# Sums of x for the first norm: from four casts and eight ones-products a tile to fp32 additions on GpSimd and two products

### What does this kernel compute?

```python
def layer_norm(x, g, b):
    xf = x.astype(jnp.float32)
    mu = jnp.mean(xf, axis=-1, keepdims=True)
    var = jnp.mean(jnp.square(xf - mu), axis=-1, keepdims=True)
    y = (xf - mu) * lax.rsqrt(var + LN_EPS) * g.astype(jnp.float32) + b.astype(jnp.float32)
    return y.astype(x.dtype)

def trunk_layer(x, st_re, st_im, st_pool, st_conv, start_pos, p):
    mix, h_re, h_im, v_rows, pool_buf = token_mix(x, st_re, st_im, st_pool, start_pos, p)   # ends in merged @ p['w_o']
    x1 = layer_norm(ALPHA * x + mix, p['ln1_g'], p['ln1_b'])
    ff, conv_buf = conv_ffn(x1, st_conv, p['ffn_w_up'], p['ffn_conv_w'], p['ffn_conv_b'], p['ffn_w_down'])
    x2 = layer_norm(ALPHA * x1 + ff, p['ln2_g'], p['ln2_b'])
    ...
```

### Which lines change?

For the four tiles of 512, ScalarE no longer casts x. GpSimd instead makes three fp32 additions a tile, each of two channel groups at once (128 x 1024 values): groups 0-1 with 2-3, then with 4-5, then with 6-7. The partial sum lies in xb's own memory, seen as fp32 (xbf); the third addition writes the two remaining groups as bf16 into groups 4 and 5 of xb. PE then sums x with two products where there were eight; the eight of the squares stay. PE waits for all three additions of the tile, and so does DVE before it overwrites x. On GpSimd the additions and the casts of L1753 come in turn. The tile of 128 stays as it was.

```diff
@@ -193,6 +193,8 @@
             "gate_full", "th_done", "br_full", "mul_done", "mg_done", "prod_full", "res_done", "x_ready", "stat_full", "mean_out",
             "var_in", "rs_done", "nm_done", "id_done", "xb_done", "up_full", "y_done", "tap_done", "conv_done", "gelu_done",
             "mult_done", "cso_done", "csp_done")]
+    x_summed = nc.alloc_semaphore("x_summed")
+    xbf = mem.place("xbf", (nc.sbuf_base + 63) // 64 * 64, [128, KC, NT // 2])
     d_cps = [nc.alloc_semaphore(f"d_cps{i}") for i in range(2)]
     d_cso = [nc.alloc_semaphore(f"d_cso{i}") for i in range(2)]
     xt_names = ["w0", "w1"] + [f"y{i}" for i in range(4)]
@@ -1590,9 +1592,12 @@
                 else:
                     stat_wo()
                 pe.wait_ge(x_ready, ub + 4 * i + 4)
-                for p, r in ((p1, xb[:, :, c0:c0 + n]), (p2, sq1[i % 2][:, :, 0:n])):
-                    for dc in range(KC):
-                        x = pe.matmul(p[:, 0:n], ones_bf[:], r[:, dc], start=dc == 0, stop=dc == KC - 1)
+                if i < 4:
+                    pe.wait_ge(x_summed, 12 * l + 3 * (i + 1))
+                for p, r in ((p1, xb[:, 4:6, c0:c0 + n] if i < 4 else xb[:, :, c0:c0 + n]), (p2, sq1[i % 2][:, :, 0:n])):
+                    last = r.shape[1] - 1
+                    for dc in range(last + 1):
+                        x = pe.matmul(p[:, 0:n], ones_bf[:], r[:, dc], start=dc == 0, stop=dc == last)
                     x.then_inc(stat_full, 1)
 
             def pe_norm():
@@ -1615,7 +1620,8 @@
                         act.wait_ge(stat_full, 10 * m + 2 * (i - 1))
                     if not i and not q:
                         act.wait_ge(br_full, 120 * (l + 1))
-                    A.ok(act.copy(xb[:, 2 * q:2 * q + 2, c0:c0 + n], buf[:, :, 0:n]))
+                    if i == 4:
+                        A.ok(act.copy(xb[:, 2 * q:2 * q + 2, c0:c0 + n], buf[:, :, 0:n]))
                     A.ok(act.activation(sq1[i % 2][:, 2 * q:2 * q + 2, 0:n], buf[:, :, 0:n], AF.Square), x_ready)
 
                 def finish(i, q):
@@ -1707,6 +1713,8 @@
                     x = x1b[u][:, :, 0:n]
                     if k == 0:
                         dve.wait_ge(rs_done, 5 * m + i + 1)
+                        if i < 4:
+                            dve.wait_ge(x_summed, 12 * l + 3 * (i + 1))
                     if k % 2 == 0:
                         dve.wait_ge(x_ready, ub + u + 1)
                         tok[u] = V.ok(dve.tensor_tensor(x, x, mean1[i % 2][:, 0:n].unsqueeze(1).to_broadcast([128, 2, n]), ALU.subtract))
@@ -1745,12 +1753,38 @@
                 return after
 
             def pool_norm():
-                for u in range(20):
-                    c0, n = TILES[u // 4]
-                    q = u % 4
+                def quad(v):
+                    return v.rearrange("p a (b c) -> p a b c", b=2)
+
+                def sum_x(i, q):
+                    c = TILES[i][0]
+                    pool.wait_ge(res_done, 40 * m + 8 * i + 2 * q + 2)
+                    if not i and q == 1:
+                        pool.wait_ge(br_full, 120 * (l + 1))
+                    t = xbf[:, 0:4, c // 2:c // 2 + 256].rearrange("p (a b) c -> p a b c", a=2)
+                    G.own()
+                    G.ok(pool.tensor_tensor(t if q < 3 else quad(xb[:, 4:6, c:c + 512]), quad(x1b[4 * i][:]) if q == 1 else t,
+                                            quad(x1b[4 * i + q][:]), ALU.add), x_summed)
+
+                def cast(i, q):
+                    c0, n = TILES[i]
+                    u = 4 * i + q
                     pool.wait_ge(id_done, 2 * (ub + u + 1))
-                    pool.wait_ge(stat_full, 10 * m + 2 * (u // 4) + 2)
+                    pool.wait_ge(stat_full, 10 * m + 2 * i + 2)
                     G.ok(pool.tensor_copy(xb[:, 2 * q:2 * q + 2, c0:c0 + n], x1b[u][:, :, 0:n]), xb_done)
+
+                for i in range(4):
+                    for q in range(1, 4):
+                        sum_x(i, q)
+                        if i > 1:
+                            cast(i - 2, q)
+                    if i:
+                        cast(i - 1, 0)
+                for q in range(1, 4):
+                    cast(2, q)
+                for i in (3, 4):
+                    for q in range(4):
+                        cast(i, q)
 
             return sp_norm, pe_norm, act_norm, dve_norm, pool_norm, stats
```

### Where does the old version spend its time?

How to read it: one execution, slowest core, us unless ns; L and a number is a source line. 1 busy time by engine, 2 the same in 40 slices (tenths; PEclk the granted TensorE clock), 3 DMA queues, 4 the chain that set the end, 5 groups by cost and what they waited for, 6 DMA issues and landing times.

```text
span 2192.2 us, 36266 instructions; the slowest of 8 cores (2179.0 to 2192.2 us)
## 1 busy us (share of the span) xinstructions
PE 2017.9 (92%) x12416; PEld 999.3 (46%) x12416; DVE 1479.4 (67%) x2016; ACT 1099.7 (50%) x1975; POOL 176.5 (8%) x230
## 2 busy tenths in 40 slices
PE   5798999999899999899857979999998999998996
PEld 2454444444444444444524544444443444444444
DVE  7767477646989999624537865444479899994335
ACT  3645332337766667434445443332377666763435
POOL 3001100001200000001210011000022000000000
PEclk9899999999999999999988989999998999999998
DMA  9327264313244422104271261721313433211142
GB/s 163 75 40 152 63 107 80 91 40 124 107 83 79 71 39 44 62 28 136 73 183 39 61 163 21 146 42 41 106 77 109 82 68 67 44 35 60 49 135 87
DMA packets 112351, 179.25 MB, mean 82 GB/s; under 512 B 45326, under 2 KB 76782, under 8 KB 109068
## 3 DMA queue, kind: packets, MB, share of 16 engines
q0 software_dynamic: 20768, 70.46, 19.3%
q1 hardware_dynamic: 91404, 106.48, 15.6%
HBM read 195.11 MB, written 52.71 MB: 113 GB/s over the span
## 4 chain that ended last, share of the span: by engine, by line
PE 63%; DVE 16%; issue 10%; ACT 7%; DMA 2%; SPq 1%; POOL 1%; DVEq 0%; ACTq 0%; POOLq 0%
PE ps L1424 16%; PE ps L2185 14%; PE ps L2065 10%; DVE y L2153 7%; PE ps L1437 7%; PE ps L2168 5%; ACT y L2082 2%; PE ps L470 2%; DVE gb L2129 2%; ACT y L2085 1%; PE ps L1846 1%; PE ps L1595 1%; PE ps L514 1%; PE ps L501 1%; DVE gbf L161 1%
## 5 line engine op out<-in xcount | busy, mean ns | idle before, releaser
L2065 PE MATMUL ps<-xb,wup 128*128 128x512 bf16 x2816 | 621.3, 381 | 21.4 <-DVE y L2153 21.2
L2065 PEld LDWEIGHTS ps<-xb,wup 128*128 128x128 bf16 x2816 | 274.1, 98 | 349.2 <-issue 39.3
L2153 DVE SCALAR_TENSOR_TENSOR y<-ps,spm,y 128x1023 f32<-128x1023 f32 (+1 forms) x352 | 429.4, 1275 | 5.7 <-ACT y L2113 3.4
L2185 PE MATMUL ps<-gb,wdn 128*128 128x512 bf16 (+1 forms) x1760 | 329.1, 350 | 12.3 <-DVE y L2153 12.3
L1450 ACT ACTIVATE th<-ps,halfb 128x512 f32<-128x512 f32 (+1 forms) x240 | 149.2, 623 | 347.4 <-PE ps L1424 338.1
L1424 PE MATMUL ps<-xb,wm 128*128 128x512 bf16 (+1 forms) x1440 | 293.5, 347 | 0.0
L2185 PEld LDWEIGHTS ps<-gb,wdn 128*128 128x128 bf16 x1760 | 158.5, 98 | 182.2 <-issue 17.9
L2113 ACT ACTIVATE y<-ps,spm 128x1024 f32<-128x1024 f32 x176 | 210.6, 1215 | 0.2 <-issue 0.2
L1424 PEld LDWEIGHTS ps<-xb,wm 128*128 128x128 bf16 x1440 | 130.3, 98 | 135.9
L1462 DVE SCALAR_TENSOR_TENSOR mA<-th,ps 128x512 f32<-128x512 f32 (+1 forms) x160 | 97.3, 608 | 140.2 <-PE ps L1437 132.2
L2129 DVE TENSOR_TENSOR gb<-y,y 128x1024 bf16<-128x1024 f32 x88 | 107.9, 1226 | 53.8 <-ACT y L2085 49.2
(11 more groups left out here) (370 smaller groups left out, 2573.9 us busy)
## 6 DMA issues: line engine op xcount, KB each, us to landing
wup<-w_up POOLq DMA_DIRECT2D x44, 512.0 KB, 5.8
wm<-w_m POOLq DMA_DIRECT2D x12, 1088.0 KB, 10.5
res<-xh SPq DMA_DIRECT2D x24, 512.0 KB, 2.6
wdn<-w_dn POOLq DMA_DIRECT2D x22, 512.0 KB, 8.6
xy<-res SPq DMA_DIRECT2D x20, 512.0 KB, 7.5
dz<-zst SPq DMA_DIRECT2D x16, 512.0 KB, 5.0
zf<-dz SPq DMA_DIRECT2D x16, 512.0 KB, 5.8
res<-xy SPq DMA_DIRECT2D x16, 512.0 KB, 2.6
```

The lines of the kernel that those rows point to most:

```text
L2065: x = pe.matmul(slot(nn)[:, 512 * hf:512 * hf + 512], w[:, k, j, :], xb[:, k, c0:c0 + 512], start=k == 0, stop=k == KC - 1)
L2153: tok[j] = V.ok(dve.scalar_tensor_tensor(y, slot(use + j)[:, 0:1024 - sh], taps(ch)[2 - sh], y, ALU.mult, ALU.add), tap_done if sh == 2 el ...
L2185: x = pe.matmul(pb, wdn[:, k, dc * 128:(dc + 1) * 128], gb[:, phys(k), c0:c0 + n], start=k == 0, stop=k == NPAIR - 1)
```

### How long did it take before?

| what | value |
|---|---|
| time, median of 3 runs | 2196.07 us (2191.85 to 2524.55) |
| the profiled execution's own time | 2193.77 us |
| its span, slowest core | 2192.2 us (cores 2179.0 to 2192.2) |
| busy over the span | PE 2017.9 us (92%), DVE 1479.4 (67%), ScalarE 1099.7 (50%), GpSimd 176.5 (8%) |
| granted TensorE clock, mean by core | 0.962 to 0.968 |
| casts of x on ScalarE (L1618) | x40: 32 of 128x1024 at 1032 to 1047 ns, 8 of 128x256 at 387 to 392 ns |
| casts on GpSimd (L1753) | 32 of 128x1024, mean 1424 and 1436 ns; 8 of 128x256, mean 401 ns |

### What did the forecast say?

The prediction took PE to bound the first half of the first norm and DVE the second. DVE's loss, less waits and PE's saving, +17 - 2 - 5 = +10 us, gave 2206 us, range 2188 to 2227 us.

### Did it help?

The kernel now needs 0.57% more time.

| | before | after |
|---|---|---|
| median | 2193.96 us | 2205.66 us |
| ratio of after to before, 95% interval | | 1.0057 (1.0037 to 1.0076) |
| profiled execution's own time | 2193.77 us | 2205.48 us |
| its span, slowest core | 2192.2 us | 2203.7 us |
| busy PE / DVE / ScalarE / GpSimd | 2017.9 / 1479.4 / 1099.7 / 176.5 us | 2000.1 / 1500.0 / 1071.3 / 249.8 us |

The changed kernel is slower by 0.57%, about 12.5 us, with an interval from 8 to 17 us. PE and ScalarE have less to do, DVE has the same 2016 instructions and is busy 20.6 us longer.

A forecast was written before the change was run, and what follows sets the result against it.

The forecast's parts named there:

- PE sets the first half, DVE the second: First norm: PE full in its first half, DVE nearly full in the second, 14.38 of 15 us, chain through DVE from about 538 us.
- ScalarE's 33 us of casts bring almost nothing: ScalarE: removing 32 casts of 1.04 us, about 33 us, brings almost nothing because they lie beside the chain.
- An addition on GpSimd takes 2.1 us or a little more: GpSimd: each of 24 added additions reads two inputs, estimated at 2.1 us or a little more against a cast's 1.04 us.
- A collision holds DVE's next operation with two SBUF inputs by 1.4 us: DVE: a GpSimd addition starting behind one DVE operation holds the next but one for some 1.4 us; PSUM additions keep 0.67 us.
- Two in three of 18 collide, 12 in all, DVE loses 17 us, 2 of them in waits it has anyway: Tiles 1 to 3, both layers: two in three of 18 additions collide, costing DVE 17 us, some 2 us within tile 1 waits.
- PE's saved products give 5 us, the first two tiles of each layer: PE: 48 fewer ones-products save 10.4 us in all, but only about the first two tiles of each layer count, 5 us.
- The other side: First norm: additions mostly fit beside DVE's PSUM additions, collisions cost under 0.3 us, PE's saving comes nearly whole, ending at 2188 us.

### Why the prediction came true, and which term was off

The stage spoken of is the first norm of a layer, from DVE's first residual addition to its last: 73.4 us in layer 0 and 72.6 us in layer 1 before, 80.2 and 79.8 us after. The tiles are counted from the first.

**The main cause.** The 24 GpSimd additions read SBUF and so hold up DVE, which sets the pace of this stage from about 30 us after its start. Without them, with the savings kept, the kernel took 2190.36 us; with them but without PE's wait for them 2206.28 us on the same chip: 15.9 us. So PE's new wait for the finished sum costs nothing, and the stages were 80.2 and 79.8 us with it and without it. With fills of 2.66 us in their place, which read nothing, it took 2186.59 us.

**PE sets the first half, DVE the second.** Forecast from DVE's 4.86 busy us of 15 in an early stretch and 14.38 of 15 in a later one. It held, but the border lay earlier than the forecast had read it from the chain of waits, 50 us after the start of the stage of layer 0: in both kernels DVE's waits for PE end some 26 us after the start.

**ScalarE's 33 us of casts bring almost nothing.** Right: with only these 32 casts left out the kernel took 2193.80 us, against 2192.64 us with them, a ratio of 1.0003 (0.9992 to 1.0013).

**An addition on GpSimd takes 2.1 us or a little more.** It took 2.34 to 2.36 us undisturbed in the first tile. The estimate doubled the cast's 1.04 us for the second input, and was 0.25 us short. The Trainium skill, "GPSIMD Engine Reference", section "Elementwise — side-by-side cycle accounting", gives 4497 ns for an fp32 addition of 2048 elements; half of it, an estimate of 2.25 us for 1024, is nearer to the trace.

**A collision holds DVE's next operation with two SBUF inputs by 1.4 us.** It was 1.36 to 1.76 us: the subtractions took 2.77 to 2.98 us and the multiplications 2.58 to 2.60 us instead of 1.22 us, while DVE's addition with a PSUM input kept its 0.68 us beside them. The row that the forecast read for this last point, at 539.94 us, lies after the cast's end at 538.94 us and did not show it yet. The Trainium skill, "SBUF — State Buffer", section "Who interferes with whom", says that a DVE instruction with two SBUF inputs contends with a GpSimd instruction that reads SBUF and not with one that only writes. The traces agree with both halves: the same subtraction took 2.80 us beside an addition and 1.22 us beside a fill, which only writes.

**Two in three of 18 collide, 12 in all, DVE loses 17 us, 2 of them in waits it has anyway.** There were 14 collisions, all but the first two additions of the second tile in each layer; these two fell where DVE waited for PE or for 1/std. Summed over 1.22 us each, the 14 cost 21.5 us. Not all of it is net: the casts behind the additions on GpSimd shift, and hit DVE less than they would without additions. DVE's 32 subtractions and multiplications of 128x1024 in layer 0 took 54.2 us, and 45.6 us with the additions left out, 8.6 us and not the 10.8 us of the seven collisions. The net cost in the two stages was 16.5 us, against 15 us forecast.

**PE's saved products give 5 us, the first two tiles of each layer.** This is the term that was mis-sized. The 48 products gave 2.5 us: the stages took 73.2 and 72.8 us with ScalarE's casts alone left out, and 71.9 and 71.6 us when PE also made two products of x where it had made eight. Only the first tile of each layer counts. The sums of the second tile come at about 524 us in layer 0, and there DVE had just turned into the limit: its waits for PE in the residual additions behind the first tile fell from 10.0 to 8.7 us, by one tile's 1.3 us and no more.

The sum was +15 - 5 = +10 us, against +16.5 - 2.5 = +14 us in the stages. The kernel's 12.5 us, with an interval from 8 to 17 us, agrees with those 14 us. The closeness of 2206 us to the measured 2205.66 us is therefore in part luck. The cost was put 1.5 us too low and the saving 2.5 us too high, which makes the change 4 us too small. But it was added to 2196.07 us, the median of three executions of the kernel before, and over 21 later executions on one chip that kernel's median was 2192.64 us: a base some 3.4 us too high made up for nearly all of it.

**The other side, that collisions cost under 0.3 us each,** did not occur; each cost 1.4 us or more.

### What carries over to other kernels?

Before work is moved to an idle GpSimd, look at what DVE does in the same stretch: if it is nearly full with operations of two SBUF inputs, as here, a long GpSimd operation that reads SBUF is paid for by DVE. Look for the pair's trace in the kernel before (one kind of operation at two lengths, the longer ones beside GpSimd's work) and price the new work by the time that is left of it when DVE comes back. A saving on PE counts only up to the tile where DVE stops waiting for PE.

### What did the runs show of the hardware that was not expected?

The loss is mutual. GpSimd's addition took 3.17 us where it was issued about 1 us before DVE's multiplication ended, 2.35 us alone; its cast took 2.03 to 2.06 us where it was issued while DVE was in such an operation, 1.04 us alone. It looks as if the two engines took turns, each addition and cast with a DVE operation between them. The casts did this before the change too: 10 of the 32 subtractions and multiplications of layer 0 took 1.45 to 2.06 us there instead of 1.22 us.

Putting longer GpSimd work that reads nothing ahead of the casts made the stage shorter, 70.8 against 71.9 us with no such work, and the kernel 2186.59 against 2190.36 us: so how busy GpSimd is does not set the price. That the later moment of the casts is the reason rests on the sums of DVE's groups (44.7 against 45.6 us); it was not tried by itself.
